# An encoder layer on eight cores: table loads, spatial gating, a weight reload and the last chunk are put in other places

### Which function is being tuned?

```python
def layer(x, c, ...):
    mod = jax.nn.silu(c) @ w_ada + b_ada
    shift, scale, gate = jnp.split(mod, 3, axis=-1)
    h = rmsnorm(x, norm_g) * (1.0 + scale[:, None, :]) + shift[:, None, :]
    a, ga, u, v, gb, ma, mb = jnp.split(h @ w_in, IN_SPLITS, axis=-1)
    y_a = fourier_branch(a, w_fmix, b_fmix) * jax.nn.silu(ga)   # 2-D DFT over rows and channels, real part, then a map per group
    y_b = sgu_branch(u, v, sgu_ln_g, sgu_ln_b, w_s, b_s) * jax.nn.silu(gb)  # u * (w_s @ layernorm(v) + b_s), in chunks of 128 rows
    merged = jax.nn.sigmoid(ma) * (y_a @ w_pa) + jax.nn.sigmoid(mb) * (y_b @ w_pb)
    return x + gate[:, None, :] * (merged @ w_out)
# the output is rmsnorm(layer(x), final_g)
```

### What was edited?

The table loads behind the first A block come after the `Gd` loads, and after both V sections in program order; the broadcast tables are laid out in full by the host. The last first-stage DFT of each A block is run later: behind the last transposes in the first block, behind the first V group of tile 4 in the second. In tiles 0, 1 and 4 `sgu` comes after GA. The map of Z's second half for tiles 5 to 7 moves from the GA of tile 5 to the GB of tile 6, where nothing has read it yet. In tile 8 both late chunks of tile 7 are run after GB, and the load of `w_out` follows them. The odd `gate_mul` go to VectorE, in pairs, in the first four merge steps. The very last chunk is squared, scaled and stored in halves.

```diff
     def late_tabs():
-        tab(lnb_f, dram_ap(ln_b, 0, [[0, 128], [1, 512]]))
-        tab(bs_bc, dram_ap(b_s, 0, [[0, 128], [1, 512]]))
+        tab(lnb_f, ln_b.ap())
+        tab(bs_bc, b_s.ap())
...
     def gate_mul(off, k):
-        S.op("pool", lambda e: e.tensor_tensor(out=w_out_sb[:, k, :], in0=w_out_sb[:, k, :], in1=fv(off, 1024), op=ALU.mult),
+        S.op(("pool", "dve")[k % 2], lambda e: e.tensor_tensor(out=w_out_sb[:, k, :], in0=w_out_sb[:, k, :], in1=fv(off, 1024), op=ALU.mult),
...
-    late_tabs()
+    A.fe(5)
+    A.flush()
     s3_begin(1)
-    A.fe(5)
     for tb in pair:
         v_section(tb)
+    late_tabs()
...
-    for tb in pair:
-        sgu(tb)
-    w_out_load()
     final_tab()
     gate_load(0, 0)
     gate_load(1, 1)
     ga_section(T0, 0, 0, lambda fc: z_tr(1, fc))
+    sgu(T0)
+    w_out_load()
     ga_section(TB1, 0, 1)
+    sgu(TB1)
...
-    mul_order = ((0, 1), (2, 3), (4,), (5,), (6,), (7,), (), ())
+    mul_order = ((0, 1), (2, 3), (4, 5), (6, 7), (), (), (), ())
...
-            elif T != 4 and sec in (1, 2):
+            elif T == 8 and sec == 1:
+                out_chunk(ptb, prev, 2, OS[2])
+                out_chunk(ptb, prev, 3, OS[3])
+                w_out_load()
+            elif T == 4 and sec == 2:
+                w_out_load()
+            elif T not in (4, 8) and sec in (1, 2):
                 out_chunk(ptb, prev, sec + 1, OS[sec + 1])
...
-        v_section(tb)
+        v_section(tb, (lambda: (A2.flush(), s3_begin(0))) if T == 4 else None)
...
+            if T == 6:
+                z_tr(1, fc)
...
-        sgu(tb)
+        if T != 4:
+            sgu(tb)
         if t == 0:
             gate_fetch(u)
-            w_out_load()
-        ga_section(tb, u, t, (lambda fc: z_tr(0, fc)) if T == 4 else (lambda fc: z_tr(1, fc)) if T == 5 else None)
+        ga_section(tb, u, t, (lambda fc: z_tr(0, fc)) if T == 4 else None)
+        if T == 4:
+            sgu(tb)
...
-                out_chunk(tb, T, j, OS[j], split=(j == 0))
-                if j:
+                out_chunk(tb, T, j, OS[j], split=(j == 0), last=(j == 3))
+                if j in (1, 2):
```

More of the change, by code:

```diff
@@ L222, in build_nc @@
     b_adaT = din("b_adaT", [128, 16])
-    b_adaG = din("b_adaG", [D])
+    b_adaG = din("b_adaG", [128, D])
     norm_gT = din("norm_gT", [128, 8])
@@ L231, in build_nc @@
     ln_gT = din("ln_gT", [128, 4])
-    ln_b = din("ln_b", [512])
+    ln_b = din("ln_b", [128, 512])
     w_sT = din("w_sT", [128, 512])
-    b_s = din("b_s", [512])
-    final_g = din("final_g", [D])
+    b_s = din("b_s", [128, 512])
+    final_g = din("final_g", [128, D])
     identb = din("identb", [128, 128], BF16)
@@ L358, in final_tab @@
     def final_tab():
-        S.dma("sp", [lambda e: e.dma_start(out=fg_bc, in_=dram_ap(final_g, 0, [[0, 128], [1, D]]))], "s_tb3", writes=["fg"])
+        S.dma("sp", [lambda e: e.dma_start(out=fg_bc, in_=final_g.ap())], "s_tb3", writes=["fg"])
     def late_tabs():
@@ L613, in finish, with out_chunk @@
             fins.pop(0)()
-    def out_chunk(tb, T, j, k, split=False):
-        si = stat2(1)
+    def out_chunk(tb, T, j, k, split=False, last=False):
+        si = stat2(2 if last else 1)
         row0 = T * 512 + j * 128
@@ L633, in out_chunk @@
                 reads=[("ps", b)] + hk, writes=hk)
+            if last:
+                S.op("act", lambda e, half=half: e.activation(
+                    out=bv(O_XSR + 6144 + 1024 * half, 512), in_=xv[:, half * 512:(half + 1) * 512], func=AF.Square, scale=0.03125,
+                    accum_out=stat[:, 0, si + half:si + half + 1]),
+                    reads=hk, writes=[("st", si + half)] + gk(O_XSR + 6144 + 1024 * half, 1024))
+                if half == 0:
+                    finish()
+        if last:
+            S.op("dve", lambda e: e.scalar_tensor_tensor(out=stat[:, 1, si:si + 1], in0=stat[:, 0, si:si + 1], scalar=EPS,
+                                                         in1=stat[:, 0, si + 1:si + 2], op0=ALU.add, op1=ALU.add),
+                 reads=[("st", si), ("st", si + 1)], writes=[("st1", si)])
+            S.op("pool", lambda e: e.tensor_tensor(out=stat[:, 1, si:si + 1], in0=stat[:, 1, si:si + 1], in1=mh_sb[:, 0:1], op=ALU.pow),
+                 reads=[("st1", si), "mh"], writes=[("st1", si)])
+            for half in range(2):
+                hs = slice(half * 512, (half + 1) * 512)
+                hk = gk(XS[k] + 2048 * half, 2048)
+                S.op("dve", lambda e, hs=hs: e.scalar_tensor_tensor(out=xv[:, hs], in0=xv[:, hs], scalar=stat[:, 1, si:si + 1],
+                                                                    in1=fg_bc[:, hs], op0=ALU.mult, op1=ALU.mult),
+                     reads=hk + [("st1", si), "fg"], writes=hk)
+                out_tokens.append(S.dma("sp", [lambda e, hs=hs: e.dma_start(out=yu.ap()[row0:row0 + 128, hs], in_=xv[:, hs])],
+                                        "s_st%d" % (k if half else (k + 2) % 4), reads=hk, writes=[("yout", row0, half)]))
+            return
         jo = O_TYB if T in (0, 1, 3) else O_XSR + 6144
@@ L666, in gate_bias @@
     def gate_bias(n, k):
-        S.dma("sp", [lambda e: e.dma_start(out=fv(XS[k], 1024)[0:n, :], in_=dram_ap(b_adaG, 0, [[0, n], [1, D]]))],
+        S.dma("sp", [lambda e: e.dma_start(out=fv(XS[k], 1024)[0:n, :], in_=b_adaG.ap()[0:n, :])],
               "s_x%d" % k, writes=gk(XS[k], 4096))
@@ L705, in fm_group, with v_section @@
         return b
-    def v_section(tb):
+    def v_section(tb, between=None):
         vb = []
@@ L715, in v_section @@
                  reads=gk(tb.h, 8192) + wink[SEC["V"]], writes=[("ps", b)])
+            if between and j == 0:
+                between()
             S.op("dve", lambda e, b=b, j=j: e.bn_stats(out=bnst[:, j, :], in_=ps[b][:]), reads=[("ps", b)], writes=[("bnst", j)])
@@ L890, in body, with flush @@
                     hooks[q]()
+        def flush(self):
             while self.pend:
@@ L1053, in build_nc @@
         byd = T == 2 or T >= 4
-        if T == 4:
-            s3_begin(0)
         def after(sec):
@@ L1273 @@
         "w_pa": blk(rows_k(w_pa, 4)), "w_pb": blk(rows_k(w_pb, 4)), "w_out": blk(rows_k(w_out, 8)),
-        "b_adaT": f(b_ada[:2 * D].reshape(16, 128).T), "b_adaG": f(b_ada[2 * D:]),
+        "b_adaT": f(b_ada[:2 * D].reshape(16, 128).T), "b_adaG": f(np.tile(b_ada[2 * D:], (128, 1))),
         "norm_gT": f(norm_g.reshape(8, 128).T),
         "wfm": f(w_fmix.transpose(1, 0, 2).reshape(128, 512)),
-        "b_fmixT": f(b_fmix.T), "ln_gT": f(sgu_ln_g.reshape(4, 128).T), "ln_b": sgu_ln_b,
+        "b_fmixT": f(b_fmix.T), "ln_gT": f(sgu_ln_g.reshape(4, 128).T), "ln_b": f(np.tile(sgu_ln_b.reshape(1, 512), (128, 1))),
         "w_sT": f(w_s[:, kp][:, :, kp].transpose(2, 0, 1).reshape(128, 512)),
-        "b_s": f(b_s[:, kp].reshape(512)), "final_g": final_g,
+        "b_s": f(np.tile(b_s[:, kp].reshape(1, 512), (128, 1))), "final_g": f(np.tile(final_g.reshape(1, D), (128, 1))),
     }
```

### What did one profiled run look like?

How to read it: one execution, slowest core, us unless ns; L and a number is a source line. 1 busy time by engine, 2 the same in 40 slices (tenths; PEclk the granted TensorE clock), 3 DMA queues, 4 the chain that set the end, 5 groups by cost and what they waited for, 6 DMA issues and landing times.

```text
span 1262.8 us, 19703 instructions; the slowest of 8 cores (1249.7 to 1262.8 us)
## 1 busy us (share of the span) xinstructions
PE 1203.5 (95%) x6128; PEld 564.2 (45%) x6128; DVE 700.2 (55%) x1133; ACT 474.9 (38%) x818; POOL 318.8 (25%) x406
## 2 busy tenths in 40 slices
PE   5799689999999999998999999999998999999997
PEld 0254344444444455545444444444443444444443
DVE  0384285554857668857556355445554663564544
ACT  1384232233323458845423432334232333332322
POOL 0131022461131232201721311312225413122111
PEclk9899899999999999999999999999999999999999
DMA  8999696325465278844430331413326315124121
GB/s 272 257 256 149 169 156 145 100 84 167 138 178 195 75 239 270 272 148 128 97 110 24 109 110 62 138 42 96 97 76 141 122 45 145 59 83 118 51 84 67
DMA packets 91123, 166.59 MB, mean 132 GB/s; under 512 B 39818, under 2 KB 52490, under 8 KB 89870
## 3 DMA queue, kind: packets, MB, share of 16 engines
q1 hardware_dynamic: 80606, 138.98, 35.4%
q0 software_dynamic: 9120, 17.96, 9.5%
q10 hardware_dynamic: 1296, 8.40, 2.0%
HBM read 143.41 MB, written 31.47 MB: 138 GB/s over the span
## 4 chain that ended last, share of the span: by engine, by line
PE 86%; DMA 8%; DVE 2%; POOL 1%; issue 1%; ACT 1%; ACTq 0%; SPq 0%; POOLq 0%; DVEq 0%
PE ps L702 43%; PE ps L621 13%; PE ps L814 6%; PE ps L820 6%; PE ps L505 6%; PE ps L712 5%; DMA arena<-w_ada 3%; DMA arena<-Gd 2%; PE ps L462 2%; DMA arena<-xA 1%; PE ps L515 1%; DMA Gd<-arena 1%; DMA arena<-xB 1%; PE ps L758 1%; PE ps L780 1%
## 5 line engine op out<-in xcount | busy, mean ns | idle before, releaser
L702 PE MATMUL ps<-arena 128*128 128x512 bf16 x2688 | 606.9, 381 | 5.4 <-ACT arena L806 3.5
L702 PEld LDWEIGHTS ps<-arena 128*128 128x128 bf16 x2688 | 262.7, 98 | 321.6 <-issue 16.5
L806 ACT ACTIVATE arena<-ps 128x512 bf16<-128x512 f32 x192 | 112.1, 595 | 243.4 <-PE ps L702 203.9
L825 POOL TENSOR_TENSOR arena<-arena 128x512 bf16<-128x512 bf16 x84 | 112.7, 1341 | 295.5 <-DVE arena L823 295.4
L621 PE MATMUL ps<-arena 128*128 128x512 bf16 x768 | 171.3, 379 | 0.4 <-DVE arena L823 0.4
L817 DVE TENSOR_TENSOR arena<-ps,arena 128x512 bf16<-128x512 f32 x96 | 66.2, 690 | 189.9 <-PE ps L814 187.5
L635 ACT ACTIVATE arena<-arena 128x1024 bf16<-128x1024 f32 x48 | 50.7, 1057 | 217.8 <-DVE arena L631 217.7
L408 POOL TENSOR_TENSOR stat<-stat,eps_sb 128x1 f32<-128x1 f32 (+1 forms) x114 | 28.8, 253 | 391.4 <-ACT arena L635 290.4
L421 ACT ACTIVATE arena<-arena 128x1024 bf16<-128x1024 f32 x96 | 101.3, 1055 | 69.0 <-DMA arena<-xB 45.5
L427 DVE TENSOR_SCALAR arena<-arena,stat 128x1024 bf16<-128x1024 f32 x96 | 84.7, 909 | 69.3 <-POOL stat L410 69.1
L621 PEld LDWEIGHTS ps<-arena 128*128 128x128 bf16 x768 | 75.1, 98 | 91.1 <-issue 1.5
(11 more groups left out here) (76 smaller groups left out, 930.6 us busy)
## 6 DMA issues: line engine op xcount, KB each, us to landing
arena<-xB SPq DMA_DIRECT2D x96, 512.0 KB, 4.5
arena<-xA SPq DMA_DIRECT2D x48, 512.0 KB, 6.8
yu<-arena SPq DMA_DIRECT2D x48, 512.0 KB, 2.8
arena<-w_ada SPq DMA_DIRECT2D x24, 512.0 KB, 5.2
arena<-w_in POOLq DMA_DIRECT2D x9, 1024.0 KB, 16.4
arena<-w_ada ACTq DMA_DIRECT2D x8, 1024.0 KB, 23.9
Gd<-arena SPq DMA_DIRECT2D x48, 128.0 KB, 5.4
arena<-Gd SPq DMA_DIRECT2D x12, 512.0 KB, 8.6
```

The costliest lines, as they stand in the source:

```text
L702: S.pe([lambda e, kc=kc: e.matmul(ps[b][:], lhsT=w_in_sb[:, sec, kc, col:col + 128], rhs=tb.hT[:, kc, :], start=(kc == 0), stop=(kc == 7)) ...
L806: S.op("act", lambda e, b=b, so=so: e.activation(out=bv(so, 512), in_=ps[b][:], func=AF.Sigmoid), reads=[("ps", b)], writes=gk(so, 1024))
L825: S.op("pool" if dmc < 7 else "dve", lambda e: e.tensor_tensor(out=tb.mg[:, dmc, :], in0=tb.mg[:, dmc, :], in1=bv(sl[1], 512), op=ALU.add) ...
```

### How long did it take before?

| what | before |
|---|---|
| time, median of 3 runs | 1262.79 us (1261.84 to 1263.67) |
| the profiled execution's own time | 1264.34 us |
| its span on the slowest core (core 4) | 1262.8 us |
| spans of all cores | 1249.7 (core 2) to 1262.8 us |
| busy: TensorE (PE) / VectorE (DVE) / ScalarE (ACT) / GpSimd (POOL) | 95% / 55% / 38% / 25% |
| chain that ended last | PE 86%, DMA 8%, DVE 2% |
| longest wait of TensorE for a `Gd` load, core 4 / core 2 | 11.8 / 6.4 us |

### Faster or slower?

Change in run time: -1.8%.

The changed kernel takes 1240.61 us (median) against 1262.82 us for the kernel before in the same rounds, a ratio of 0.9822 with a 95% interval of 0.9803 to 0.9842: faster by 22.2 us. The profiled execution's own time is 1239.81 us, its span 1238.0 us on core 3, now the slowest.

A forecast was written before the change was run, and what follows sets the result against it. The prediction took TensorE, busy for 95% of the span, to bound the kernel. Its terms, 5 + 2 - 1 + 9 - 3 + 3 + 1 = 16 us of gain, gave 1247 us, range 1239 to 1256 us.

The forecast's parts named there:

- TensorE bounds the kernel, so its waits come off the end: Whole kernel: TensorE is busy for 95% of the span, so time lost in its waits comes off nearly one for one.
- The tables share the DMA engines with the scratch loads and cost 5 us of the 11.8 us scratch wait: First Fourier scratch block: loading the tables behind the scratch loads removes 5 us of TensorE's 11.8 us wait.
- The last first-stage DFT no longer stalls, which gives 2 us: Line 515: with that DFT no longer stalled, 2 us of the 6.0 us of waits there go.
- The scratch store starts later and costs 1 us: Fourier scratch: the last store starts later, which takes back about 1 us.
- Gating behind GA gives 9 us: Channel map, tiles 0, 4 and 5: 6.6 us of waits for VectorE's gating, slow matmuls and short waits go, 9 us.
- the map in tile 6 costs 3: Tile 6: the map starts right behind V, where four banks wait for ScalarE's normalization, about 3 us of new waits.
- The reload in tile 8 gives 3 us: Tile 8: the earlier weight reload and gate products split over two engines remove 3 us of TensorE's waits.
- The danger that the forecast saw for tile 4: Tile 4: VectorE's in-order products wait for late weights; with late tables some 20 us, 1267 us; chance of slower 0.03.
- The last chunk in halves gives 1 us: Tail: halving the last chunk shortens ScalarE's square and the final store, about 1 us.

### Why was the prediction nearly right in time, and too low in one term?

The forecast was 1247 us, a gain of 16 us; it came to 1240.61 us, a gain of 22.2 us, near the lower end of the range of 1239 to 1256 us. **Main cause of the measured gain:** the table loads no longer go ahead of the loads of the Fourier scratch. That one move, with two tables laid out in full, put into the old kernel by itself, took it from 1262.35 to 1252.13 us, 10.2 us and nearly half of the whole gain, and took TensorE's wait for the first scratch block from 5.4 to 11.8 us on the eight cores to none.

- *TensorE bounds the kernel, so its waits come off the end.* Right, and the waits cost more than their length. Its share of the span rose from 95% to 97% with the same matmuls. The gains of the stretches of TensorE's timeline (14.5 - 1.1 + 1.4 + 1.7 + 7.6 - 7.6 + 4.2 us) add up to 20.7 us; with 0.7 us ahead of the first V group and 0.2 us elsewhere they make the 21.6 us by which the mean span of the cores fell, from 1255.9 to 1234.4 us. About 7 us of that is not waiting but matmul time (1203.0 to 1196.1 us): behind the longest wait the granted clock was 0.50, and sixteen DFT matmuls took 1.86 us where they took 1.06 us later. The forecast had counted slow matmuls behind a wait only at the channel map.
- *The tables share the DMA engines with the scratch loads and cost 5 us of the 11.8 us scratch wait.* This is the step that failed: the mechanism was right, the size not. The forecast gave the tables a part of the wait and left the rest standing; moved alone, they were worth 10.2 us. With the tables in front, the first scratch load took 27.1 us from issue to landing on average of the eight cores; in the changed kernel, with the tables behind it, it takes 15.4 us. Those 11.7 us are more than the mean wait of 8.1 us: the first block now lands 25.1 to 27.2 us after the first V group, and TensorE asks for it at 27.6 us. A wait of this kind is the difference of two arrival times, so all of it went, and with it slow matmuls: with the tables alone moved, TensorE's busy time up to the first merge fell from 79.1 to 76.3 us. Putting the tables ahead again, laid out in full, brought back 4.3 us of wait on average; with two of them read from one row with stride zero as well, 7.4 us, against 8.1 us in the old kernel. The Trainium skill, page "DMA: Bandwidth & Descriptors", section "Queues, rings and completion order", says that on each DMA engine descriptors are consumed in ring order, but that a later one may finish its write before an earlier one. The traces agree with both. On core 4 of the old kernel all loads from the first table to the last scratch block landed in the order of the queue. On core 4 of the changed kernel the first scratch block, queued ahead of the tables, landed at 121.3 us and the first table at 126.7 us; but the last scratch block, queued ahead of that table too, landed behind it, at 129.8 us.
- *The last first-stage DFT no longer stalls, which gives 2 us.* Right in the waits: the two waits of that DFT for VectorE's copies right ahead of V in tiles 0 and 4, 1.4 and 0.8 us, are gone on every core. A new wait of 0.8 us at the transposes ahead of V in tile 0 takes a part back.
- *The scratch store starts later and costs 1 us.* In tiles 0 and 1 it cost nothing: the first scratch load is issued 10.7 us after the first V group instead of 8.4 us, but the block still lands 0.4 to 2.5 us before it is asked for. In tile 4, where the last store was also moved back, four cores wait 0.8 to 3.0 us for the scratch (one core waited 0.8 us before), and the other four wait 0.5 to 2.6 us at the same place for ScalarE. The stretch before it gained 1.4 us.
- *Gating behind GA gives 9 us, the map in tile 6 costs 3.* Partly right. Putting the gating of tiles 0 and 1 back ahead of GA cost 2.9 us of time, 3.7 us of their stretch. Tile 4 gained 1.7 us. But moving the map from tile 5 to tile 6 gave nothing: tile 5 became 7.6 us shorter and tile 6 7.6 us longer. Some 4 times 0.89 = 3.6 us of that is the map's own work; the other 4 us saved in tile 5, waits and slow matmuls, came back as new stops, because the map now starts right behind V, where four of the eight banks wait for ScalarE. The forecast had named that cost at 3 us. The 9 - 3 = 6 us came to about 3.7 + 1.7 = 5.4 us.
- *The reload in tile 8 gives 3 us.* Right, somewhat small: the tile became 4.2 us shorter on average. With the reload put back the kernel took 1244.44 to 1245.86 us; VectorE then waited 12.80 us for the weights and TensorE 5.1 us for VectorE. With the load late, sharing the products alone saved 0.5 us of the tile (88.6 to 88.1 us); so the earlier load was the cause, though it was not run without the sharing. The danger that the forecast saw for tile 4, VectorE held by a late weight load, is just this, and it did not come about in tile 4, where no such wait is in the trace.
- *The last chunk in halves gives 1 us.* Wrong: it gave nothing. From the last sum on VectorE to the end it is 1 us less (6.8 to 5.8 us on the slowest core), but the scaling of the chunk before, 1.28 us, now runs ahead of that sum and delays it by 0.9 us. The last tile took 98.46 us before and 98.42 us after.

So most of the 6 us between forecast and measurement is the tables' term. The misses of the others are about 1 us each and nearly cancel, which is luck.

Left open: the stretch from the first merge of tile 0 to the second A block became 1.1 us longer on average. In the traces that is mostly a wait of TensorE at the first merge of tile 3, for VectorE's Fourier gate or for a sigmoid, 0.2 to 2.0 us on five cores where one core waited 1.0 us before. It is there too, 0.7 to 2.7 us on five cores, when the tables alone are moved in the old kernel; what makes it is not shown. The later first-stage DFT and the halved last chunk were not run alone.

### What carries over to other kernels?

Before sizing a wait for a transfer by shares of bandwidth, compare when the block that is waited for lands with when it is asked for: whatever sits ahead of it in the queue and isn't needed sooner belongs behind it, and a shift as long as the wait takes away all of it, with the slow matmuls behind. A tail is measured from the last matmul: work that is shortened at the very end can be paid for by work that is moved ahead of it. An engine that runs in order should not be given work on data that lands late, however free it is: it passes the wait on to what is queued behind. Work moved away from a stall is only worth moving if the new place has free buffers; here the map met a full set of banks and gave back all that it had gained.

### What did the runs show of the hardware that was not expected?

Reading a small table with stride zero, 128 times from one row, cost about 3 us of TensorE's wait when it went ahead of other loads (7.4 against 4.3 us), and nothing measurable behind them (1241.04 against 1240.33 us).

Products of two arrays on VectorE and GpSimd seem to take turns, by tile 8 of the changed kernel on core 3 (start us, length us):

```profile
936.22 1.23 DVE L719 TENSOR_TENSOR arena<-arena 128x1024 bf16<-128x1024 bf16 x1 [5.80 <-DMA arena<-w_out]
936.25 3.20 POOL L719 TENSOR_TENSOR arena<-arena 128x1024 bf16<-128x1024 bf16 x1 [13.33 <-DMA arena<-w_out]
938.55 1.97 DVE L719 TENSOR_TENSOR arena<-arena 128x1024 bf16<-128x1024 bf16 x1
...
942.36 2.13 POOL L719 TENSOR_TENSOR arena<-arena 128x1024 bf16<-128x1024 bf16 x1
942.56 2.48 DVE L427 TENSOR_SCALAR arena<-arena,stat 128x1024 bf16<-128x1024 f32 x1 [0.84 <-POOL stat L410]
```

GpSimd's first product ends at 939.45, 2.0 us after VectorE's at 937.45, though they started together, and its later one takes 2.13 us. VectorE's second product ends at 940.52, 1.07 us after GpSimd's; its scaling of a row ends at 945.04, 0.55 us after GpSimd's product at 944.49. Each looks like a short operation that began when the other engine let go; alone, VectorE's scaling took 0.74 us in the same tile. Not everything waits: VectorE's two sums that read a PSUM bank took their usual 0.69 and 0.68 us at 937.36 and 937.96, while GpSimd's first product was under way. The Trainium skill, page "GPSIMD Engine Reference", section "1. Specifications", lists GpSimd's SBUF interfaces as shared with VectorE, with contention when VectorE runs in a perf mode with two ports or has two inputs in SBUF; these rows agree, with 1.97 us for VectorE's second product against 1.23 us for its first. So splitting the products over the two engines bought little parallel time, which fits the 0.5 us that it saved of tile 8 with the late reload.
